# Where the 1/rms of the up projection is multiplied in a fused two-layer decoder, and how the 22 inner tiles are split into three blocks

## The chip, the cores and the metric

The kernel runs on one core of one Trainium2 chip. Its time is the device time of one execution in microseconds (us). The core has a matrix engine (PE, TensorE; PEld is its weight load), a vector engine (DVE), an activation engine (ACT), a general engine (POOL) and a queue engine (SP) that here issues the weight transfers. Each engine works through its own list of instructions in order and waits on semaphores for the others.

## What is computed

One inference step of a decoder with two layers over 576 tokens (512 of a prompt, 64 new ones), model width 1024. Each layer is "half a feed-forward block, a mixer, half a feed-forward block"; the first mixer is a gated linear recurrence, the second a windowed attention that reads keys and values computed between the layers. The part that the change touches is the feed-forward block (four of them, f = 0 to 3; D_FF = 22 * 128):

```python
def rms_norm(x, g):
    y = xf * lax.rsqrt(jnp.mean(xf * xf, axis=-1, keepdims=True) + EPS)
    return (y * g.astype(jnp.float32)).astype(x.dtype)

def swiglu(x, w_gu, w_down):
    gu = x @ w_gu
    return (jax.nn.silu(gu[..., :D_FF]) * gu[..., D_FF:]) @ w_down

x = x + 0.5 * swiglu(rms_norm(x, ...), ffn_w_gu, ffn_w_down)
...
kv = rms_norm(x, p['kv_norm']) @ p['w_kv']     # after the first layer
```

The factor 1/rms is one number per token, so it may be multiplied in anywhere behind a product: once for the gate (ahead of silu), and once for the up half, either on the inner tile or on the result of the down product.

## The kernel before

Everything lies with features on partitions and tokens along the row: x is 8 tiles of 128 x 576. Each float32 operand is split into a rounded part ("hi", made by ACT) and a rest ("lo", made by DVE), and each product is three passes of matmuls (hi*hi, hi*lo, lo*hi), so every weight tile costs one ACT and one DVE instruction before PE can use it.

**Pairs.** The gate and up weights of inner tile g (g counts through all four blocks, 0 to 87) form a "pair", computed as a 2x2 block product with seven instead of eight multiplications: products named P1, P4 (of the pair before), P2, P5, P6, P3, P7 in that order on PE, twelve matmuls each. Around them ACT copies partial sums out of PSUM (`snap_1`, `snap_5`, `snap_v1`, `snap_v2`) and DVE forms the sums of weights (`sum_x14`, `sum_x23`), the rests (`lo_a`, `lo_x12`, `lo_x43`, `lo_a22`), and of the pair before the gate (`gate_sum`, `gate_scaled`), and the hidden tile (`hidden`, `hid_lo`). The order on DVE is written out by hand in `window`; for the first three pairs of each feed-forward block it is `first_windows`, in which also the reciprocal `invert` stands. PE's P1 of pair g waits for `hid_made` of pair g-2, and P3 for `snap_5` of its own pair, which ACT reaches only behind `hid_hi` of the pair before (that one waits for `hid_made`).

**Blocks of tiles.** The 22 inner tiles are worked in three chunks, CHUNKS = (0,8), (8,16), (16,22). Behind each chunk stand eight "down jobs", one for each tile of x, that multiply the chunk's hidden tiles with the down weights: 48 matmuls for each job of 8 tiles, 36 for one of 6. DVE evacuates each job into x. For the first two chunks this takes two instructions: line 1530 multiplies the result in PSUM by -0.5/rms in place, line 1533 adds it to x. For the last chunk the hidden tiles are already multiplied by 1/rms (line 1449, in `hidden`), and one instruction (line 1533) does it.

**Between blocks.** The last chunk of f = 1 ends in `mixer_out`, where each evacuated tile of x is at once scaled, combined and split for the next feed-forward block (`x_t1`, `x_sums`, `x_lo`; line 1603 is the evacuation there). The weights of keys and values (w_kv, two jobs) are loaded early into the unused tiles 6 and 7 of act_hi and act_lo, free because the last chunk has 6 tiles, and are split at the end of `mixer_out`. f = 3 is entered by the same `mixer_out`, behind jobs of 8 tiles and without w_kv.

Of the kernel before, what the change touches and what calls it, by code (L numbers as in the profile page):

```python
# [7 lines left out]
ALU = mybir.AluOpType  # L8
# [3 lines left out]
P = 128  # L12
D_MODEL, SEQ, DEC_BATCH, DEC_SEQ = 1024, 512, 8, 8
NS = DEC_BATCH * DEC_SEQ
NT = SEQ + NS
HT = NT // 2
KD = D_MODEL // P
FT = 22
HF = FT // 2
# [32 lines left out]
A11, A12, A22, X1, X2, X4, X3 = range(7)  # L52
BW = 4 * P

CHUNKS = ((0, 8), (8, 16), (16, 22))
NORD = (0, 4, 1, 5, 2, 6, 3, 7)
STD_BLOCK = (0, 2, 5, 7)

# [47 lines left out]
def build(nc, A):  # L106

    base, KT, ACT_JOBS, RUNS = plan()
# [5 lines left out]
    kv_jobs = (base["kv"], base["kv"] + 1)  # L114
# [9 lines left out]
    with ExitStack() as ctx:  # L124
# [8 lines left out]
        x = sb("x", [P, KD, NT])  # L133
# [11 lines left out]
        rstd = sb("rstd", [P, NT])  # L145
# [39 lines left out]
        y = take(NT)  # L185
# [217 lines left out]

        def std_raw(j):
            if j in kv_jobs:
                return (act_hi_f, act_lo_f)[j - base["kv"]][:, 6 * NT:6 * NT + D_MODEL]
            at = BW * STD_BLOCK[slot_of[j]]
            return raw[:, at:at + KT[j] * P]

# [26 lines left out]
        def two(ap, n=2):  # L436
            return ap.rearrange("p (a n) -> p a n", a=n)
# [27 lines left out]
        def _(sp):  # L465
# [34 lines left out]
            def ffn(f):  # L500
                for c in range(len(CHUNKS)):
                    g0, g1, c0 = pairs_of(f, c)
                    for g in range(g0, g1):
                        if g > 0:
                            pair(g, g0, c0)
                        if f == 1 and c == 2 and g == g0 + 1:

                            sp.wait_ge(job_done, base["dn", 1, 1] + KD)
                            for i, j in enumerate(kv_jobs):
                                sp.dma_start(std_raw(j), A["w_kv"][i]).then_inc(kv_landed, 16)  # L510
                    for m in range(KD):
                        n = NORD[m]
                        a, b = (A["w_dn"][2 * KD * f + KD * i + n] for i in range(2))
                        parts = ((a[:, 0:8 * P],), (a[:, 8 * P:HF * P], b[:, 0:5 * P]), (b[:, 5 * P:HF * P],))[c]
                        std_job(c0 + m, parts, g1)

            def products(j0, rows):
# [435 lines left out]
        def _(act):  # L953
            def prep(c):

                if c in kv_jobs:
                    act.wait_ge(kv_landed, 32)
                else:
                    act.wait_ge(raw_landed[slot_of[c]], landed_at[c])
                if c >= 2:  # L960
                    act.wait_ge(job_done, c - 1)
                nc.scalar.activation(w_hi[:, c % 2, 0:KT[c] * P], std_raw(c), ACT.Copy).then_inc(hi_made, 1)  # L962
# [82 lines left out]

            def kv_hi(n):

                if n < 6:
                    act.wait_ge(job_done, base["kv"])
                else:  # L1050
                    act.wait_ge(lo_made, base["kv"] + 2)
                nc.scalar.activation(act_tile(act_hi, n), x[:, n, :], ACT.Copy,
                                     scale=params[:, MIX_GAIN[1], n:n + 1]).then_inc(xs_hi_made, 1)

# [313 lines left out]
        def _(dve):  # L1368
# [7 lines left out]
            def own(ins):  # L1376

                dve.wait_ge(dve_chain, mark(ins))
# [65 lines left out]
            def hidden(g):  # L1444
                dve.wait_ge(silu_made, g + 1)
                dve.wait_ge(c22_made, g + 1)
                if g % FT >= CHUNKS[2][0]:

                    own(nc.vector.tensor_tensor(y, y, rstd[:, :], ALU.mult))
                nc.vector.tensor_tensor(y[:, HT:NT], y[:, HT:NT], c22, ALU.mult)  # L1450
                dve.wait_ge(p4_done, g + 1)
                nc.vector.tensor_tensor(y[:, 0:HT], ps[:, bank_a(g), 0:HT], y[:, 0:HT], ALU.mult).then_inc(hid_made, 1)
# [54 lines left out]
            def ffn(f, s, stat_in, stat_out):  # L1507
                for c in range(len(CHUNKS)):
# [16 lines left out]
                    for m in range(KD):  # L1525
                        j, n = c0 + m, NORD[m]
                        acc = ps2(j % 2)
                        dve.wait_ge(job_done, j + 1)
                        if not last:
                            own(nc.vector.scalar_tensor_tensor(acc, acc, -0.5, two(rstd[:, :]), ALU.mult, ALU.mult))  # L1530
                        if j:
                            dve.wait_ge(dve_evac, evac(j - 1))
                        nc.vector.scalar_tensor_tensor(two(x[:, n, :]), acc, -0.5 if last else 1.0, two(x[:, n, :]),  # L1533
                                                       ALU.mult, ALU.add).then_inc(dve_evac, 1)
                        prep_next(j)
                        if last:
                            split_x(s, m, stat_out)
                        elif m == 5:
                            sum_x14(g1)
                            lo_a(g1)  # L1540
                            sum_x23(g1)
                        elif m == 6:
                            lo_x12(g1)
# [225 lines left out]
            def keys():  # L1769
# [5 lines left out]
                                                   ALU.subtract).then_inc(xs_ready, 1)  # L1775
                invert(3)
                dve.wait_ge(side_stored, 16 * 3)
                dve.wait_ge(job_done, j + 1)
                k_acc = ps2(2)
                for h in range(N_KV):  # L1780
# [330 lines left out]
```

## Time and profile before

| | us |
|---|---|
| median of three timed runs | 2001.24 (2000.2 to 2002.15) |
| the profiled execution | 2002.23 |
| its span, first to last instruction | 2000.4 |
| PE busy | 1956.7 (98%) |
| DVE busy | 1487.8 (74%) |
| ACT busy | 963.8 (48%) |
| mean granted TensorE clock | 0.994 |

PE is busy nearly all of the span, so what counts is where it waits; the share of DVE is a mean over stages that differ much. A timeline row gives start, duration, engine, line, operation, out<-in, shapes, and in square brackets how long the engine had been idle before and what ended that.

### The profile page before, as it was taken

How to read it: one execution, taken by the hardware profiler on the slowest of the kernel's cores; microseconds unless marked ns; L12 is line 12 of the kernel's file. 1: busy time of each engine (PE TensorE's matmuls, PEld its weight loads, DVE VectorE, ACT ScalarE, POOL GpSimd, SP SyncE). 2: the span in 40 equal slices, each digit the busy share in tenths (PEclk: the TensorE clock that was granted, in tenths of full speed). 3: DMA queues.
4: the chain of work that ended last, by engine and by line, in shares of the span. 5: the costliest groups of instructions: out<-in, count | busy, mean ns of one | idle time of the engine just before them, and what ended most of it. 6: DMA issues, size and time to landing. Idle time of an engine off the chain costs nothing.

```text
span 2000.4 us, 35086 instructions
## 1 busy us (share of the span) xinstructions
PE 1956.7 (98%) x14489; PEld 1930.4 (96%) x14489; DVE 1487.8 (74%) x2139; ACT 963.8 (48%) x1508; POOL 55.4 (3%) x80
## 2 busy tenths in 40 slices
PE   6999999999999999999999999999999999999998
PEld 6999999999999999999999999999988999999997
DVE  7957948778789848759789488496576797596684
ACT  7534524437756515425555245154365654253352
POOL 0000000002200000000000000000010000000000
PEclk9999999999999999999999999999999999999998
DMA  3222222222222312222212223123200122222221
GB/s 137 106 89 83 104 85 85 96 85 85 75 88 80 111 64 102 97 98 80 90 68 87 91 98 106 64 98 123 83 24 1 64 104 97 75 95 96 85 90 64
DMA packets 55152, 172.70 MB, mean 86 GB/s; under 512 B 6320, under 2 KB 12752, under 8 KB 54976
## 3 DMA queue, kind: packets, MB, share of 16 engines
q1 hardware_dynamic: 53200, 166.09, 23.9%
q0 software_dynamic: 784, 3.04, 0.5%
q8 instruction: 115, 1.88, 0.4%
q10 hardware_dynamic: 1008, 1.31, 0.2%
q14 instruction: 45, 0.37, 0.1%
HBM read 167.72 MB, written 3.69 MB: 86 GB/s over the span
## 4 chain that ended last, share of the span: by engine, by line
PE 90%; DVE 5%; ACT 3%; issue 2%; DMA 0%; DVEq 0%; ACTq 0%
PE ps L583 46%; PE ps L556 39%; PE ps L809 1%; PE ps L834 1%; PE ps L819 1%; DVE gw L1381 1%; ACT xs_hi L1121 1%; PE ps L914 0%; DVE gw_f L1677 0%; PE ps L682 0%; DVE xs_lo L1381 0%; ACT temp L1116 0%; DVE x L1603 0%; PE ps L690 0%; ACT gw L984 0%
## 5 line engine op out<-in xcount | busy, mean ns | idle before, releaser
L583 PE MATMUL ps<-xs_hi,gw 128*128 128x288 f32 x4928 | 998.4, 296 | 27.5 <-DVE gw L1381 15.9
L583 PEld LDWEIGHTS ps<-xs_hi,gw 128*128 128x128 f32 x4928 | 795.4, 188 | 32.8 <-DVE gw L1381 17.4
L583 PE MATMUL ps<-xs_lo,gw 128*128 128x288 f32 x2464 | 728.0, 295 | 0.0
L583 PEld LDWEIGHTS ps<-xs_lo,gw 128*128 128x128 f32 x2464 | 463.5, 188 | 0.3
L1381 DVE TENSOR_TENSOR gw<-raw,gw 128x1024 fp32r<-128x1024 f32 (+1 forms) x352 | 382.5, 1090 | 55.8 <-ACT gw L984 33.3
L556 PE MATMUL ps<-act_lo,w_hi 128*128 128x288 f32 x1664 | 356.2, 296 | 0.0
L556 PE MATMUL ps<-act_hi,w_hi 128*128 128x288 f32 x1664 | 355.9, 296 | 0.0
L556 PE MATMUL ps<-act_hi,w_lo 128*128 128x288 f32 x1664 | 355.9, 295 | 0.0
L962 ACT ACTIVATE w_hi<-raw 128x1024 fp32r<-128x1024 f32 (+1 forms) x140 | 141.2, 1009 | 369.8 <-PE ps L556 365.2
L556 PEld LDWEIGHTS ps<-act_hi,w_hi 128*128 128x128 f32 x1664 | 267.9, 189 | 0.1
L556 PEld LDWEIGHTS ps<-act_lo,w_hi 128*128 128x128 f32 x1664 | 268.0, 189 | 0.0
L556 PEld LDWEIGHTS ps<-act_hi,w_lo 128*128 128x128 f32 x1664 | 267.9, 189 | 0.0
L1381 DVE TENSOR_TENSOR w_lo<-raw,w_hi 128x1024 fp32r<-128x1024 f32 (+1 forms) x140 | 164.6, 1175 | 51.0 <-ACT w_hi L962 50.0
L1530 DVE SCALAR_TENSOR_TENSOR ps<-ps,rstd 128x576 f32<-128x576 f32 x64 | 49.1, 767 | 200.6 <-PE ps L556 200.6
L984 ACT ACTIVATE gw<-raw 128x1024 fp32r<-128x1024 f32 x88 | 93.3, 1060 | 86.3 <-DVE raw L1418 84.2
L973 ACT ACTIVATE gw<-raw 128x1024 fp32r<-128x1024 f32 x88 | 93.1, 1058 | 61.3 <-PE ps L583 61.3
L1411 DVE TENSOR_TENSOR raw<-raw 128x1024 f32<-128x1024 f32 x88 | 107.2, 1219 | 0.0
L556 PE MATMUL ps<-xs_hi,w_hi 128*128 128x256 f32 (+2 forms) x448 | 97.8, 300 | 3.1 <-ACT gw_f L1226 3.1
L1533 DVE SCALAR_TENSOR_TENSOR x<-ps,x 128x576 f32<-128x576 f32 x88 | 66.7, 758 | 43.8 <-PE ps L556 37.1
L556 PE MATMUL ps<-xs_lo,w_hi 128*128 128x256 f32 (+2 forms) x448 | 97.1, 299 | 0.0
L556 PE MATMUL ps<-xs_hi,w_lo 128*128 128x256 f32 (+2 forms) x448 | 96.8, 298 | 0.0
L990 ACT ACTIVATE gw<-raw 128x1024 fp32r<-128x1024 f32 x88 | 92.5, 1051 | 0.0
(212 smaller groups left out, 1951.1 us busy)
## 6 DMA issues: line engine op xcount, KB each, us to landing
raw<-w_gu SPq DMA_DIRECT2D x176, 512.0 KB, 4.1
raw<-w_dn SPq DMA_DIRECT2D x32, 512.0 KB, 3.6
raw<-w_dn SPq DMA_DIRECT2D x32, 384.0 KB, 3.2
raw<-w_dn SPq DMA_DIRECT2D x32, 320.0 KB, 3.2
raw<-w_rec SPq DMA_DIRECT2D x20, 512.0 KB, 3.3
raw<-w_dn SPq DMA_DIRECT2D x32, 192.0 KB, 2.4
raw<-w_out SPq DMA_DIRECT2D x8, 512.0 KB, 3.3
raw<-w_q SPq DMA_DIRECT2D x8, 512.0 KB, 3.4
```

The lines of the kernel that those rows point to most:

```text
L556: ins = nc.tensor.matmul(ps[:, 2 * slot + c, 0:width], wv(a, w, kw), halves(b, o, width), start=first and n == 0, stop=last and n == 2)
L583: ins = nc.tensor.matmul(ps[:, bank, 0:HT], gv(wt, w)[:, 0, p * P:(p + 1) * P], xb(xt, p, b)[:, 0, :], start=start and i == n == 0, stop=s ...
L809: ins = nc.tensor.matmul(ps[:, b0 + b // 2, c:c + hi - lo], q, kdup[p:p + 64, g, lo:hi], start=True, stop=True)
L819: ins = nc.tensor.transpose(ps[:, 6 + t // 4, (t % 4) * P:(t % 4 + 1) * P], prob[h % 2][:, (t + 1) * P:(t + 2) * P], ident[:, :])
L962: nc.scalar.activation(w_hi[:, c % 2, 0:KT[c] * P], std_raw(c), ACT.Copy).then_inc(hi_made, 1)
L973: nc.scalar.activation(gv(g_hi, A11, 2), pair_raw(g, R_A11, 2), ACT.Copy).then_inc(a_hi_made, 1)
L984: nc.scalar.activation(gv(g_hi, X1, 2), pair_raw(g, R_X1, 2, 3), ACT.Copy).then_inc(x12_hi_made, 1)
L990: nc.scalar.activation(gv(g_hi, X4, 2), pair_raw(g, R_A21, 2, 3), ACT.Copy).then_inc(x43_hi_made, 1)
L1381: nc.vector.tensor_tensor(out, a, b, ALU.subtract).then_inc(made, 1)
L1411: nc.vector.tensor_tensor(pair_raw(g, R_X1, 2), pair_raw(g, R_A21).broadcast_to([P, 2, BW]), pair_raw(g, R_A22, 2), ALU.add).then_inc(x14_ ...
L1530: own(nc.vector.scalar_tensor_tensor(acc, acc, -0.5, two(rstd[:, :]), ALU.mult, ALU.mult))
L1533: nc.vector.scalar_tensor_tensor(two(x[:, n, :]), acc, -0.5 if last else 1.0, two(x[:, n, :]), ALU.mult, ALU.add).then_inc(dve_evac, 1)
```

## The change

- The chunks become (0,6), (6,14), (14,22): the first has 6 tiles, the last 8.
- `hidden` multiplies y by 1/rms in every window, 88 times instead of 24.
- The down results of all chunks are evacuated by one instruction; line 1530 goes (64 instructions).
- The last chunk now fills act_hi and act_lo, so w_kv is loaded into `keep`, where there is room for one of the two: the second is loaded when the first has been split. `prep` waits for each alone, `keys` waits until both are split before it writes `keep`, and `kv_hi` needs no other wait for tiles 6 and 7.
- The two parts in which the middle chunk's down weights are loaded become 5 and 3 tiles instead of 3 and 5.

```diff
-CHUNKS = ((0, 8), (8, 16), (16, 22))
+CHUNKS = ((0, 6), (6, 14), (14, 22))
...
             if j in kv_jobs:
-                return (act_hi_f, act_lo_f)[j - base["kv"]][:, 6 * NT:6 * NT + D_MODEL]
+                return keep[:, 0:D_MODEL]
...
                         if f == 1 and c == 2 and g == g0 + 1:
-                            sp.wait_ge(job_done, base["dn", 1, 1] + KD)
-                            for i, j in enumerate(kv_jobs):
-                                sp.dma_start(std_raw(j), A["w_kv"][i]).then_inc(kv_landed, 16)
+                            sp.wait_ge(side_stored, 16 * 3)
+                            sp.dma_start(keep[:, 0:D_MODEL], A["w_kv"][0]).then_inc(kv_landed, 16)
+                        if g == 2 * FT + 1:
+                            sp.wait_ge(lo_made, base["kv"] + 1)
+                            sp.dma_start(keep[:, 0:D_MODEL], A["w_kv"][1]).then_inc(kv_landed, 16)
...
-                        parts = ((a[:, 0:8 * P],), (a[:, 8 * P:HF * P], b[:, 0:5 * P]), (b[:, 5 * P:HF * P],))[c]
+                        parts = ((a[:, 0:6 * P],), (a[:, 6 * P:HF * P], b[:, 0:3 * P]), (b[:, 3 * P:HF * P],))[c]
...
                 if c in kv_jobs:
-                    act.wait_ge(kv_landed, 32)
+                    act.wait_ge(kv_landed, 16 * (c - base["kv"] + 1))
...
-                if n < 6:
-                    act.wait_ge(job_done, base["kv"])
-                else:
-                    act.wait_ge(lo_made, base["kv"] + 2)
+                act.wait_ge(job_done, base["kv"])
...
-                if g % FT >= CHUNKS[2][0]:
-
-                    own(nc.vector.tensor_tensor(y, y, rstd[:, :], ALU.mult))
+
+                own(nc.vector.tensor_tensor(y, y, rstd[:, :], ALU.mult))
...
-                        if not last:
-                            own(nc.vector.scalar_tensor_tensor(acc, acc, -0.5, two(rstd[:, :]), ALU.mult, ALU.mult))
                         if j:
                             dve.wait_ge(dve_evac, evac(j - 1))
-                        nc.vector.scalar_tensor_tensor(two(x[:, n, :]), acc, -0.5 if last else 1.0, two(x[:, n, :]),
+                        nc.vector.scalar_tensor_tensor(two(x[:, n, :]), acc, -0.5, two(x[:, n, :]),
...
                 dve.wait_ge(side_stored, 16 * 3)
+                dve.wait_ge(lo_made, j + 2)
```

How the instructions stand, at the three places that the prediction speaks of. Lines below the first edits carry numbers lower by 1 to 4 in the changed kernel.

DVE in the first windows of f = 0, before: from the gate of pair 0 (`gate_scaled`) through `lo_x43` of pair 1 and `hidden` of pair 0 (y, in temp) to the weights of pair 2.

```order
L1437 TENSOR_TENSOR temp<-temp,rstd 128x576
L1381 TENSOR_TENSOR gw<-raw,gw 128x1024
L1450 TENSOR_TENSOR temp<-temp 128x288
L1452 TENSOR_TENSOR temp<-ps,temp 128x288
L1381 TENSOR_TENSOR gw<-raw,gw 128x512
L1411 TENSOR_TENSOR raw<-raw 128x1024
L1381 TENSOR_TENSOR act_lo<-temp,act_hi 128x576
```

The same stretch of DVE now:

```order
L1436 TENSOR_TENSOR temp<-temp,rstd 128x576
L1380 TENSOR_TENSOR gw<-raw,gw 128x1024
L1447 TENSOR_TENSOR temp<-temp,rstd 128x576
L1448 TENSOR_TENSOR temp<-temp 128x288
L1450 TENSOR_TENSOR temp<-ps,temp 128x288
L1380 TENSOR_TENSOR gw<-raw,gw 128x512
L1410 TENSOR_TENSOR raw<-raw 128x1024
L1380 TENSOR_TENSOR act_lo<-temp,act_hi 128x576
```

One multiplication (L1447) has come in ahead of the hidden tile's two products; the rest stands as before.

DVE at the end of the down jobs behind the first chunk of f = 0, before: the evacuations of jobs 5, 6 and 7, with the weights of the next chunk's first pair between them.

```order
L1530 SCALAR_TENSOR_TENSOR ps<-ps,rstd 128x2x288
L1533 SCALAR_TENSOR_TENSOR x<-ps,x 128x576
L1381 TENSOR_TENSOR w_lo<-raw,w_hi 128x1024
L1411 TENSOR_TENSOR raw<-raw 128x1024
L1381 TENSOR_TENSOR gw<-raw,gw 128x1024
L1418 TENSOR_TENSOR raw<-raw 128x512
L1421 TENSOR_TENSOR raw<-raw 128x512
L1530 SCALAR_TENSOR_TENSOR ps<-ps,rstd 128x2x288
L1533 SCALAR_TENSOR_TENSOR x<-ps,x 128x576
L1381 TENSOR_TENSOR gw<-raw,gw 128x1024
```

And now:

```order
L1529 SCALAR_TENSOR_TENSOR x<-ps,x 128x576
L1380 TENSOR_TENSOR w_lo<-raw,w_hi 128x768
L1410 TENSOR_TENSOR raw<-raw 128x1024
L1380 TENSOR_TENSOR gw<-raw,gw 128x1024
L1417 TENSOR_TENSOR raw<-raw 128x512
L1420 TENSOR_TENSOR raw<-raw 128x512
L1529 SCALAR_TENSOR_TENSOR x<-ps,x 128x576
L1380 TENSOR_TENSOR gw<-raw,gw 128x1024
```

The multiplication in PSUM is gone from each job, and the weight split is of 6 tiles instead of 8.

SP around the last chunk of f = 1, before (x counts equal transfers in a row):

```order
L472 DMA raw<-w_gu 128x1024 x4
L510 DMA act_hi_f<-w_kv 128x1024
L510 DMA act_lo_f<-w_kv 128x1024
L472 DMA raw<-w_gu 128x1024 x8
L497 DMA raw<-w_dn 128x768 x8
L472 DMA raw<-w_gu 128x1024 x16
```

And now:

```order
L472 DMA raw<-w_gu 128x1024 x4
L509 DMA keep<-w_kv 128x1024
L472 DMA raw<-w_gu 128x1024 x12
L497 DMA raw<-w_dn 128x1024 x8
L472 DMA raw<-w_gu 128x1024 x4
L512 DMA keep<-w_kv 128x1024
L472 DMA raw<-w_gu 128x1024 x8
```

The second half of w_kv has moved behind the down weights of the chunk and behind the weights of the first two pairs of f = 2.

## Rows read from the trace of the kernel before

**Rows 1.** The page's costliest groups: the line that goes, count, busy us and mean ns.

```profile
L1530 DVE SCALAR_TENSOR_TENSOR ps<-ps,rstd 128x576 f32<-128x576 f32 x64 | 49.1, 767 | 200.6 <-PE ps L556 200.6
```

**Rows 2.** What PE waited for in the span: total us, times, longest.

```profile
PE ps L583 <- ACT temp L1018: 6.1, 4, 1.5
PE ps L583 <- DVE xs_lo L1381: 4.2, 5, 1.6
...
PE ps L583 <- DVE temp L1452: 1.1, 4, 0.3
```

**Rows 3.** Timeline, DVE, last chunk of f = 0: `lo_x43` to `lo_x43`, one window.

```profile
323.46 1.23 DVE L1381 TENSOR_TENSOR gw<-raw,gw 128x1024 fp32r<-128x1024 f32 x1 [0.51 <-ACT gw L990]
...
325.16 0.76 DVE L1449 TENSOR_TENSOR temp<-temp,rstd 128x576 f32<-128x576 f32 x1
325.95 0.46 DVE L1450 TENSOR_TENSOR temp<-temp 128x288 f32<-128x288 f32 x1
...
334.65 1.22 DVE L1381 TENSOR_TENSOR gw<-raw,gw 128x1024 fp32r<-128x1024 f32 x1
```

**Rows 4.** The chain of waits: pairs of the middle chunk of f = 1 on PE.

```profile
749.12 87.89 PE ps L583 x660
```

**Rows 5.** Timeline, DVE, first windows of f = 0.

```profile
47.76 0.46 DVE L1450 TENSOR_TENSOR temp<-temp 128x288 f32<-128x288 f32 x1 [1.86 <-ACT temp L1000]
...
55.32 1.22 DVE L1381 TENSOR_TENSOR gw<-raw,gw 128x1024 fp32r<-128x1024 f32 x1
...
57.38 0.45 DVE L1452 TENSOR_TENSOR temp<-ps,temp 128x288 f32<-128x288 f32 x1
...
65.70 1.22 DVE L1381 TENSOR_TENSOR gw<-raw,gw 128x1024 fp32r<-128x1024 f32 x1
```

**Rows 6.** Timeline, ACT, there: `hid_hi` of pair 1, `snap_5` of pair 2.

```profile
57.87 0.68 ACT L1006 ACTIVATE act_hi<-temp 128x576 fp32r<-128x576 f32 x1 [0.28 <-DVE temp L1452]
58.46 0.39 ACT L1018 ACTIVATE temp<-ps 128x288 f32<-128x288 f32 x1
```

**Rows 7.** Timeline, PE, there: its first and its last wait.

```profile
48.73 0.37 PE L583 MATMUL ps<-xs_hi,gw 128*128 128x288 f32 x1 [0.27 <-DVE temp L1452]
...
58.99 0.37 PE L583 MATMUL ps<-xs_hi,gw 128*128 128x288 f32 x1 [1.55 <-ACT temp L1018]
```

**Rows 8.** Timeline, PE and DVE, f = 1 into f = 2.

```profile
995.05 0.29 PE L583 MATMUL ps<-xs_hi,gw 128*128 128x288 f32 x1
...
999.00 0.75 DVE L1603 SCALAR_TENSOR_TENSOR x<-ps,x 128x576 f32<-128x576 f32 x1
...
1002.51 0.40 PE L583 MATMUL ps<-xs_hi,gw 128*128 128x288 f32 x1 [0.85 <-DVE xs_lo L1381]
1004.11 0.40 PE L583 MATMUL ps<-xs_hi,gw 128*128 128x288 f32 x1 [0.93 <-DVE xs_lo L1381]
```

**Rows 9.** The chain, f = 1 into f = 2: P6, then P3.

```profile
1004.11 2.91 PE ps L583 x12
...
1008.52 3.19 PE ps L583 x24
```

**Rows 10.** The chain, into f = 3: last evacuation, P6, then P3.

```profile
1593.60 0.77 DVE x L1603
...
1598.85 1.86 PE ps L583 x12
...
1601.68 4.38 PE ps L583 x33
```

**Rows 11.** Windows: us, busy us (x) of PE, PEld, DVE, ACT, POOL, PEclk, DMA share, GB/s.

```profile
1004.40:1007.80 3.40, 3.40 (x15) 3.10 (x15) 3.40 (x5) 2.96 (x6) 0.00 (x0) 0.52 0.00 0
...
536.80:540.20 3.40, 3.40 (x16) 3.40 (x15) 0.00 (x0) 1.58 (x3) 1.47 (x1) 0.52 0.21 86
```

**Rows 12.** Timeline, PE: the wait just before the second of these.

```profile
536.49 0.55 PE L556 MATMUL ps<-xs_hi,w_hi 128*128 128x300 f32 x2 [2.42 <-ACT gw_f L1226]
```

**Rows 13.** Transfers of the second half of w_kv: KB, us from issue to landing.

```profile
act_lo_f<-w_kv SPq DMA_DIRECT2D x1, 512.0 KB, 4.1
```

## The prediction

> **What bounds the kernel now.** PE does. I read the page first, then what PE waited for, then the timeline around each of those waits, then stretches with the granted clock. What PE waited for [rows 2] names three places inside or beside the feed-forward blocks. Four times, 1.5 us each, P3 of the third pair waits for ACT's copy at line 1018. Four times, 0.3 us each, P1 of the same pair waits for the hidden tile (line 1452). And most of the 4.2 us at xs_lo is at the passage from f = 1 to f = 2 [rows 8]. In all other windows PE does not wait: a middle chunk runs 660 matmuls in 87.89 us [rows 4], so a pair of 84 takes 84 * 87.89 / 660 = 11.19 us. The evacuations of line 1530 [rows 1] are not on PE's path: DVE had been idle for 200.6 us before them, waiting for PE.
>
> **What goes.** Line 1530, 64 times 767 ns, 49.1 us of DVE, worth nothing in PE time: a job of 6 tiles takes PE 36 matmuls, 36 * 0.133 = 4.8 us by the rate of [rows 4], and DVE needs one evacuation (0.77) and one split (under 1.22). The one crowded place is job 5 of a chunk, behind which the weights of the next pair are formed. Its list there is about 0.8 + 1.0 + 1.2 + 1.2 + 1.4 = 5.6 us, which runs 0.8 over a job of 4.8 us, but the two jobs behind it have no split, so it is caught up before the next chunk's P1. Price 0; without that cover it would be 0.8 us once in each of four blocks.
>
> **What comes in.** Line 1449 in 64 more windows. One costs 325.95 - 325.16 = 0.79 us of DVE's sequence [rows 3]. In the long run it is covered, but with nothing left: the last chunk already runs with it, and there DVE goes from one lo_x43 to the next in 334.65 - 323.46 = 11.19 us with hardly a gap [rows 3]. The other way round, a window without it takes 65.70 - 55.32 = 10.38 us when DVE is late [rows 5], and 10.38 + 0.79 = 11.17. That is PE's 11.19 within the resolution. So a DVE that is on time stays on time, and a DVE that is late stays late instead of catching up 0.8 us a window. In the middle and last chunks it starts on time, or (f = 0, middle chunk, behind the constants of the recurrence) about as late as before. Price there 0; if the window were 0.05 us over PE's, 17 such windows in each of four blocks would cost up to 3.4 us.
>
> In **first_windows** it is on the path, twice. First, hidden of pair 0 begins only at 47.76, when ACT's silu is done, and P1 of pair 2 then starts at 48.73 after a wait of 0.27 [rows 5, 7]. The multiplication must stand between silu and line 1450, so this wait becomes 0.27 + 0.79 = 1.06. From there to pair 2's P3 DVE has no gap, so everything moves with it. Second, hidden of pair 1 (line 1452 at 57.38) releases hid_hi at 57.87, that lets ACT go on to snap_5 at 58.46, and this releases P3 at 58.99 [rows 5 to 7]; with its own multiplication this is another 0.79 later, and the wait becomes 1.55 + 0.79 = 2.34. Sum 1.58 for each block, 4 * 1.58 = **+6.3 us**. Windows behind it stand at the edge of the same wait and, by 11.17 against 11.19, add nothing.
>
> **The passage f = 1 to f = 2.** Before, PE begins P1 at 995.05, when the last job is through, but DVE evacuates that job only at 999.00 [rows 8]: mixer_out costs DVE more for each tile than the 4.8 us of a job of 6. The chunk now has jobs of 8 tiles, 48 * 0.133 = 6.4 us, and that case is in the trace at the entry of f = 3: there the evacuation starts at 1593.60 as PE goes on, and P6 starts 5.25 us after it [rows 10], against 1004.11 - 995.05 = 9.06 here [rows 8]. From P6 to P3 it is 1008.52 - 1004.11 = 4.41 here and 1601.68 - 1598.85 = 2.83 there [rows 9, 10]; the difference is a stretch at half clock, 0.52 of full, that follows the waits here and not there [rows 11]. So 3.8 + 1.6 = 5.4 can go. Not all does: the split of the second half of w_kv stands ahead of lo_x43, one instruction of at most 1.2 us [rows 3], and P3 will wait for part of it. Between 0 and 1.2 I take 0.7, about the middle, since nothing in the rows says how much of it P3 has to spare. **-4.7 us**. The second w_kv transfer starts when the first is split, in the course of the last job, by my estimate 2 us before its end. It takes 4.1 us [rows 13], so it lands 2 us behind that end, and ACT comes to it only behind the last parts of x, shortly before P6, which starts 5.25 us behind it [rows 10]. Slack some 2 us, price 0.
>
> **The clock.** A wait of 2.42 us [rows 12] was followed by a stretch at a granted clock of 0.52, the 1.2 GHz level [rows 11]. So were the waits of 0.85 and 0.93 us at the passage [rows 8], 1.8 together. The four waits of 1.5 us [rows 2] were followed by no such stretch. The wait at P3 will be 2.3 us, in four places, near the 2.42. A stretch costs 4.41 - 2.83 = 1.6 us [rows 9, 10]. The bounds are 0 and 4 of them, 0 to 6.3 us; since two sums of waits smaller or equal did it and 1.5 did not, I take 3: **+4.8 us**.
>
> The Trainium skill (TensorE: Matmul & The Clock Gate, "Why this matters for your kernels") says that throughput drops are avoided if there are no idle gaps over about 3 us between bursts. By that rule none of the four waits would cost clock, and the sum would be +1.6 instead of +6.4. The trace speaks against it, with a wait of 2.42 us in front of a half-clock stretch [rows 11, 12]; I go by the trace and keep the rule as a rival.
>
> **Sum.** 6.3 - 4.7 + 4.8 = +6.4 us. The profiled execution took 2002.23 us, 1.8 around its span of 2000.4; the changed kernel's would take 2008.6. The median of the runs was 2001.24, so the forecast is 2001.24 + 6.4 = **2007.6 us**, with 2 to 4 stretches instead of 3 it is 2006.0 to 2009.2.
>
> **Rivals.**
> - *The waits grow and the clock holds.* The waits at P1 and P3 grow by 1.58 a block, the passage gains, but at most one of the four waits drops the clock: 2001.24 + 6.3 - 4.7 = 2002.9, with one stretch 2004.5. For it: four of four waits of 1.5 did nothing. Against: 2.3 is nearer to 2.42 than to 1.5. This is also the skill's case. Not slower by what can be told. Chance 0.24.
> - *The multiplication finds room in first_windows.* If PE's waits there did not grow because DVE could do it while it waits (it is idle for 1.86 us before line 1450, [rows 5]), only the passage would count: 2001.24 - 4.7 = 1996.5, **faster**. It decides on whether silu's result is needed; the code multiplies y after silu, in place, so the idle time lies ahead of it. Chance 0.05.
> - *DVE becomes the bound of the windows.* If a window with the multiplication takes 11.24 and not 11.19, the first chunk's late windows, and those of the other chunks once their slack of 1 to 2 us is used up, add up to 3.4 us: 2011. The 11.19 of [rows 3] stands close to it. Chance 0.06.
> - *The second w_kv transfer comes late.* It now hangs on the split of the first. If it took 4 us more than 4.1, ACT, DVE and then P3 would wait some 2 us: 2009.6. Against: no transfers of pairs are due just then. Chance 0.05.
> - The forecast itself: chance 0.60.
>
> **How the numbers follow.** A measurement of this kernel can tell about 0.2%, 4.0 us, from no change, so "same" is 1997.2 to 2005.2. Slower: forecast 0.60, of which I leave 0.02 for sums that end below 2005.2, DVE as the bound 0.06, late transfer 0.05, together 0.69. Same: the clock holds, 0.24, and that 0.02, together 0.26. Faster: 0.05. The range goes from 2002.5, just under the rival in which the clock holds, to 2010.5; outside it are the faster case, the top of the DVE case, and mis-sized terms.
>
> **What would show it.** In the profile after, PE's waits for line 1452's successor should be four of about 1.1 us and those for ACT's copy at line 1018 (its successor) four of about 2.3. Right behind most of the latter a stretch should show PEclk near 0.5, as [rows 11] do. At the passage into f = 2 the evacuation should follow the last job at once, the waits of 0.85 and 0.93 [rows 8] should go, one of about 0.5 stay, and P3 should show a new short wait for gw. A middle chunk's 660 matmuls should again take 87.9 us. The forecast is wrong if the waits at P3 stay at 1.5, if PE waits inside middle or last chunks, or if the clock stays at 1.0 behind waits of 2.3.

## The result: 4.9 us slower, and the profile after

| | before | changed |
|---|---|---|
| median, us | 2001.99 (7 runs, 2000.2 to 2002.35) | 2006.91 (7 runs, 2005.82 to 2009.02) |
| the profiled execution, us | 2002.23 | 2005.82 |
| its span, us | 2000.4 | 2004.0 |
| PE busy, us | 1956.7 | 1955.3 |
| DVE busy, us | 1487.8 | 1486.6 |
| mean granted TensorE clock | 0.994 | 0.995 |

The ratio is 1.0024, with a 95% interval of 1.0014 to 1.0033: +4.9 us, between 2.8 and 6.6. The forecast was 2007.6, +6.4. Half of the nearness of the time itself is luck: the forecast started from a median of three runs, 2001.24, and seven runs gave 2001.99. The difference was put 1.5 us too high.

PE and DVE do about as much work as before, so the loss is in waits. The page's groups for the evacuation and, among the groups by line, the multiplication (count, busy us, mean ns, idle time before and what ended it):

```profile
L1529 DVE SCALAR_TENSOR_TENSOR x<-ps,x 128x576 f32<-128x576 f32 x88 | 66.7, 758 | 253.3 <-PE ps L558 246.6
```

```profile
L1447 DVE TENSOR_TENSOR temp<-temp,rstd 128x576 f32<-128x576 f32 x88 | 66.8, 759 | 18.8 <-ACT temp L1002 11.4
```

The 64 instructions of [rows 1] have gone, the multiplication stands 88 times instead of 24 at 759 ns. On DVE that is 49.1 us less against 64 * 0.759 = 48.6 more: even. What differs is where they stand. The removed ones had DVE idle ahead of them, as line 1529 still has (253.3 us, nearly all for PE). The multiplications have 11.4 us of waiting for ACT's silu (line 1002) ahead of them, and where DVE waits for its operand, an instruction more behind that wait makes everything behind it later by its whole length.

What PE waited for in the changed kernel (total us, times, longest), beside [rows 2]:

```profile
PE ps L585 <- ACT temp L1020: 9.9, 5, 2.3
PE ps L585 <- DVE temp L1450: 4.2, 4, 1.1
...
PE ps L585 <- DVE xs_lo L1380: 1.2, 3, 0.5
```

Three things changed. P3's wait for ACT's copy went from 1.5 to 2.3 us in each block, and there is a fifth one. P1's wait for the hidden tile went from 0.3 to 1.1. The waits for xs_lo shrank from 4.2 to 1.2 us, since the passage into f = 2 got better. The same two waits in f = 0, on the timeline of PE, to be laid beside [rows 7]:

```profile
49.45 0.37 PE L585 MATMUL ps<-xs_hi,gw 128*128 128x288 f32 x1 [1.06 <-DVE temp L1450]
...
60.51 0.37 PE L585 MATMUL ps<-xs_hi,gw 128*128 128x288 f32 x1 [2.33 <-ACT temp L1020]
```

And DVE's side of the second one, which answers to [rows 5]: the multiplication of pair 1 and the two products of its hidden tile.

```profile
57.73 0.76 DVE L1447 TENSOR_TENSOR temp<-temp,rstd 128x576 f32<-128x576 f32 x1
58.52 0.46 DVE L1448 TENSOR_TENSOR temp<-temp 128x288 f32<-128x288 f32 x1
58.90 0.45 DVE L1450 TENSOR_TENSOR temp<-ps,temp 128x288 f32<-128x288 f32 x1
```

Line 1450 is at 58.90, where its predecessor was at 57.38: 1.52 later. Two multiplications are 1.58, and this execution had begun 0.08 sooner (its line 1447 starts at 47.68, where line 1450 of before started at 47.76).

The passage from f = 1 to f = 2, PE and DVE, beside [rows 8]:

```profile
998.02 0.29 PE L585 MATMUL ps<-xs_hi,gw 128*128 128x288 f32 x1
...
998.23 0.76 DVE L1599 SCALAR_TENSOR_TENSOR x<-ps,x 128x576 f32<-128x576 f32 x1
...
1003.34 0.40 PE L585 MATMUL ps<-xs_hi,gw 128*128 128x288 f32 x1 [0.37 <-DVE xs_lo L1380]
...
1006.28 0.40 PE L585 MATMUL ps<-xs_hi,gw 128*128 128x288 f32 x1
...
1009.98 0.50 PE L558 MATMUL ps<-act_hi,w_hi 128*128 128x288 f32 x2 [0.25 <-DVE act_lo L1769]
```

DVE now evacuates the last job 0.2 us after PE has finished it, where it was 4.0 us behind. P6 starts 5.32 us after PE went on (before: 9.06). From P6 to the first matmul of P3 it is 2.94 us on the timeline. The 4.41 of [rows 9] is read from the chain, where P3 begins later; on the timeline it was 1008.14 - 1004.11 = 4.03:

```profile
1008.14 0.51 PE L583 MATMUL ps<-xs_hi,gw 128*128 128x288 f32 x1
```

A small wait of 0.25 has come in ahead of the keys' first job.

Where the 3.6 us between the two spans lie, by the starts of the same PE instruction in both traces:

| stretch | before | changed | difference | what is in it |
|---|---|---|---|---|
| start to P3 of pair 2, f = 0 | 58.99 | 60.51 | +1.52 | both waits |
| to the mixer's first wait for gw_f | 391.12 | 390.62 | -0.50 | middle chunk of f = 0, see below |
| to P6 of f = 1 | 159.15 | 158.03 | -1.12 | [rows 11]'s second half-clock stretch is not there; a wait of 0.36 is new |
| to P3 of pair 24, f = 1 | 27.74 | 29.31 | +1.57 | both waits |
| to the end of f = 1's last job | 358.05 | 359.55 | +1.50 | a half-clock stretch |
| to the keys' first job | 16.49 | 11.96 | -4.53 | the passage |
| to P3 of pair 46, f = 2 | 34.36 | 36.31 | +1.95 | both waits; the keys' two jobs take 0.4 more |
| to the attention's first wait for gw_f | 417.70 | 418.47 | +0.77 | a wait at pair 47, shown as 0.56 |
| to P3 of pair 68, f = 3 | 162.99 | 164.59 | +1.60 | both waits |
| to the end | 373.81 | 374.65 | +0.84 | a half-clock stretch; the last one begins later |

The -0.50 is in the middle chunk of f = 0, and it is line 1530's. Before, the chain of what PE was bound by ran through the evacuation of the last job ahead of it:

```profile
171.13 0.78 DVE ps L1530
...
171.93 0.76 DVE x L1533
...
177.54 5.05 PE ps L583 x36
```

Now it stays on PE:

```profile
137.44 17.57 PE ps L585 x132
```

Only there DVE has 18 short instructions (the constants of the recurrence) between the last evacuation and the weights of the next pair, so the 0.8 us of line 1530 made PE late. From its first matmul to the one behind it the chunk took 88.6 us and takes 88.1; the middle chunks of the other three blocks take 87.9 in both kernels. The runs below agree: 88.1 in every one that evacuates the first chunk in one step and leaves its middle chunk as here (the old chunks and the two tiles without among them), 88.6 and 88.9 in the two that evacuate it in two (the new chunks alone, the first chunk plain).

The 0.4 us of the keys are spread over the 96 matmuls of their two jobs, 12.48 us before and 12.86 now. They are 12.48 in both profiles with the old chunks and the old place of w_kv, and 12.85 or 12.86 in the eight others. Why these matmuls are slower is not shown.

### The profile page after: what moved, and what is told of

Read it like the earlier page. It is cut to its first block, busy times and chain, and to the rows that moved or that the text cites. A ratio compares the mean times of both kernels' runs of the same rounds, so it can differ in the third digit from the quotient of the medians.

```text
span 2004.0 us, 35087 instructions
## 1 busy us (share of the span) xinstructions
PE 1955.3 (98%) x14489; PEld 1929.7 (96%) x14489; DVE 1486.6 (74%) x2139; ACT 963.6 (48%) x1508; POOL 55.3 (3%) x80
## 4 chain that ended last, share of the span: by engine, by line
PE 90%; DVE 5%; ACT 3%; issue 2%; DMA 0%; DVEq 0%; ACTq 0%
PE ps L585 46%; PE ps L558 39%; PE ps L811 1%; PE ps L836 1%; DVE gw L1380 1%; PE ps L821 1%; PE ps L916 0%; DVE gw_f L1673 0%; DVE temp L1447 0%; PE ps L684 0%; ACT gw L986 0%; DVE w_lo L1380 0%; DMA x<-xT 0%; ACT L1002 0%; ACT xs_hi L1120 0%
## 5 line engine op out<-in xcount | busy, mean ns | idle before, releaser
L1529 DVE SCALAR_TENSOR_TENSOR x<-ps,x 128x576 f32<-128x576 f32 x88 | 66.7, 758 | 253.3 <-PE ps L558 246.6
L1008 ACT ACTIVATE act_hi<-temp 128x576 fp32r<-128x576 f32 x88 | 59.6, 678 | 48.9 <-DVE temp L1450 48.9
```

Source lines behind the costliest of these rows:

```text
L1008: nc.scalar.activation(act_tile(act_hi, tile), y, ACT.Copy).then_inc(hid_hi_made, 1)
L1529: nc.vector.scalar_tensor_tensor(two(x[:, n, :]), acc, -0.5, two(x[:, n, :]), ALU.mult, ALU.add).then_inc(dve_evac, 1)
```

## The experiments

The first four ran together on one chip, where the kernel before had a median of 2002.08 us (27 runs). The last four ran together on another, with 2002.35 (16 runs).

### The old chunks with all multiplications

The kernel before, with line 1449 in all windows and the evacuation in one step; chunks and w_kv stay as they were.

```diff
-                if g % FT >= CHUNKS[2][0]:
-                    own(nc.vector.tensor_tensor(y, y, rstd[:, :], ALU.mult))
+                own(nc.vector.tensor_tensor(y, y, rstd[:, :], ALU.mult))
...
-                        if not last:
-                            own(nc.vector.scalar_tensor_tensor(acc, acc, -0.5, two(rstd[:, :]), ALU.mult, ALU.mult))
```

> The kernel before with only the multiplication moved: y times 1/rms in all 88 windows, one instruction for each evacuation, the chunks still 8, 8 and 6. My theory (the multiplication lies on PE's path in the first windows alone: 1.58 us a block in the waits at P1 and P3, and some of the four longer waits at P3 drop the clock): 2002.0 + 6.3 + 0.6 at pair 47 + 2 or 3 half-clock stretches of 1.6, so 2012 (2010.5 to 2013.5), the passage into f = 2 as slow as before. Rival A (the loss comes from the smaller first chunk, the multiplication is hidden): within 1 us of 2002. Rival B (DVE bounds the windows): over 2015, with waits of PE inside middle chunks.

Measured: 2013.56 us (5 runs, 2011.61 to 2014.5), ratio 1.0059 (1.0047 to 1.0072), +11.5 us. What PE waited for:

```profile
PE ps L583 <- ACT temp L1018: 9.3, 4, 2.3
PE ps L583 <- DVE temp L1451: 4.2, 4, 1.1
PE ps L583 <- DVE xs_lo L1381: 4.2, 5, 1.5
```

The four pairs of waits are those of the changed kernel, the passage is that of before (4.2 us at xs_lo). So the waits come with the multiplication and not with the chunks. The windows just behind the four waits of 2.3 (columns as in [rows 11]: PEclk is the number behind POOL's, third from the end):

```profile
61.50:64.90 3.40, 3.40 (x26) 3.40 (x27) 3.37 (x5) 0.54 (x2) 0.00 (x0) 1.00 0.83 308
641.00:644.40 3.40, 3.40 (x16) 3.40 (x16) 3.37 (x5) 0.63 (x1) 0.00 (x0) 0.51 0.82 286
1053.80:1057.20 3.40, 3.40 (x17) 3.40 (x16) 2.97 (x5) 1.06 (x1) 0.00 (x0) 0.52 0.68 264
1637.50:1640.90 3.40, 2.85 (x12) 2.88 (x13) 3.40 (x4) 0.71 (x3) 0.00 (x0) 0.52 0.72 253
```

Three of four were followed by the half clock: 6.3 + 3 * 1.6 = 11.1, beside the 11.5 measured. The profiled execution, at 2014.5, the longest of the five, has a further stretch in the attention. The median lies just above the expected 2010.5 to 2013.5, and the expected wait at pair 47 did not come; more on that below.

### The new chunks alone

The changed kernel, with the multiplication in the last chunk only and two steps of evacuation in the others.

```diff
+                if g % FT >= CHUNKS[2][0]:
-                own(nc.vector.tensor_tensor(y, y, rstd[:, :], ALU.mult))
+                    own(nc.vector.tensor_tensor(y, y, rstd[:, :], ALU.mult))
...
+                        if not last:
+                            own(nc.vector.scalar_tensor_tensor(acc, acc, -0.5, two(rstd[:, :]), ALU.mult, ALU.mult))
```

> The changed kernel with the multiplication taken back: chunks 6, 8, 8 and w_kv through keep, but y multiplied in the last chunk only and two instructions for each evacuation of the others. My theory: the gain at the passage stands alone, 2002.0 - 4.7 = 1997.3, at most one half-clock stretch more or less (1995.5 to 1999); waits at P1 0.27 and at P3 1.5 us. Rival A (the chunks cost the time): 2006 or more. Rival C (the evacuation in one step gives part of the time, so that taking it back costs): 1999 to 2002.

Measured: 1997.87 us (11 runs, 1995.17 to 1999.87), ratio 0.9979 (0.997 to 0.9988), -4.2 us. It is the fastest kernel here.

```profile
PE ps L585 <- ACT temp L1020: 6.1, 4, 1.5
...
PE ps L585 <- DVE xs_lo L1380: 1.2, 3, 0.5
PE ps L585 <- DVE temp L1451: 1.1, 4, 0.3
```

The waits at P1 and P3 are back at 0.3 and 1.5, the passage stays as in the changed kernel. The two halves of the change are opposite in sign. They add up to 11.5 - 4.2 = +7.3, against +4.9 and +5.7 (below) for both at once. The rest is within what the intervals allow.

### The first chunk plain, the others multiplied

As the changed kernel, but the first chunk of each block without the multiplication and with two steps of evacuation.

```diff
+                if g % FT >= CHUNKS[1][0]:
-                own(nc.vector.tensor_tensor(y, y, rstd[:, :], ALU.mult))
+                    own(nc.vector.tensor_tensor(y, y, rstd[:, :], ALU.mult))
...
+                        if c == 0:
+                            own(nc.vector.scalar_tensor_tensor(acc, acc, -0.5, two(rstd[:, :]), ALU.mult, ALU.mult))
```

> The changed kernel with the multiplication taken back in the first chunk of each block alone (and its evacuation in two steps); it stays in the middle and last chunks. My theory (only the first windows matter): the same as with it taken back in the middle chunk too, 1997.3 (1995.5 to 1999). Rival B (the window with the multiplication is longer than PE's pair): later by up to 4 * 7 * 0.05 = 1.4 us and waits of PE inside the middle chunks.

Measured: 1998.81 us (11 runs, 1997.62 to 2000.66), ratio 0.9989 (0.998 to 0.9998).

```profile
PE ps L585 <- ACT temp L1020: 6.3, 5, 1.5
...
PE ps L585 <- DVE temp L1451: 1.1, 4, 0.3
```

The fifth wait is one of 0.17 us in the middle chunk of f = 0, which takes 88.9 us instead of 88.6. Apart from these 0.3 us, 32 multiplications in the middle chunks cost PE nothing, as the prediction had it. The profiled executions of this kernel and of the one above took 1998.03 and 1998.1.

### Two tiles without the multiplication

The changed kernel, but the first two inner tiles of each block (8 of 88) are left without 1/rms altogether. This leaves out a part of the computation.

```diff
+                if g % FT >= 2:
-                own(nc.vector.tensor_tensor(y, y, rstd[:, :], ALU.mult))
+                    own(nc.vector.tensor_tensor(y, y, rstd[:, :], ALU.mult))
```

> The changed kernel without the multiplication in pairs 0 and 1 of each block, 8 of 88; these 8 hidden tiles are left without their factor 1/rms, all else stands. My theory: all of the loss lies in these 8: waits at P1 back to 0.27 and at P3 to 1.55, no half clock there, the time 1997.3 (1995.5 to 1999). Rival B (the loss comes from 64 multiplications that wear DVE's slack down): at most 8/64 of it goes, so about 2006.

Measured: 1998.21 us (11 runs, 1997.09 to 1999.32), ratio 0.9982 (0.9974 to 0.9991).

```profile
PE ps L585 <- ACT temp L1020: 6.7, 5, 1.5
...
PE ps L585 <- DVE temp L1451: 1.1, 4, 0.3
```

Eighty multiplications of 88 stand, and the time is that of the kernel with 24, to 0.3 us. So nearly the whole cost hangs on the eight in pairs 0 and 1 of each block. The fifth wait, 0.56 us, is at pair 47, as in the changed kernel; what it costs is about what one-step evacuation gives back in f = 0.

### The changed kernel again

No edit: the same kernel, on the chip of the three below.

> The changed kernel once more, unchanged, on the chip and in the rounds of the three below. The four waits of 2.3 us before the third projection job of pair 2 and the four of 1.06 us before the first, which the first profile showed, come again by any theory, since they follow from the order of VectorE's instructions. What is open is how many of the four are followed by a stretch at the half clock (1.2 GHz): two of four in the first profile, three of four with the old chunks. Theory (the same wait is followed by it in some executions and not in others): a number between one and four, not the same places as in the first profile. Rival (the place decides): again the ones of the second and the last f, and those alone. Time 2006 to 2008 us.

Measured: 2008.04 us (8 runs, 2006.33 to 2009.4), ratio 1.0027 (1.0018 to 1.0037), +5.7. The eight waits of pair 2 and the one at pair 47 are the same to 0.01 us. (A wait of 1.03 us at 30.31 is new, but there is no half-clock stretch at 21 us as in the first profile, and PE begins pair 2 at 49.49 instead of 49.45.) The windows behind the four waits of 2.3 in the first profile of the changed kernel:

```profile
61.00:64.40 3.40, 3.40 (x28) 3.40 (x27) 3.18 (x5) 0.88 (x1) 0.00 (x0) 1.00 0.80 304
638.80:642.20 3.40, 3.40 (x18) 3.40 (x17) 3.35 (x5) 0.71 (x1) 0.00 (x0) 0.55 0.87 301
1046.50:1050.00 3.50, 3.50 (x28) 3.50 (x28) 3.46 (x5) 0.70 (x1) 0.00 (x0) 1.00 0.78 297
1629.30:1632.70 3.40, 3.35 (x15) 3.38 (x16) 3.37 (x5) 0.54 (x2) 0.00 (x0) 0.54 0.85 299
```

and in this one:

```profile
60.50:63.90 3.40, 3.35 (x15) 3.38 (x16) 3.37 (x5) 0.55 (x2) 0.00 (x0) 0.54 0.85 304
640.30:643.70 3.40, 3.40 (x17) 3.40 (x16) 3.32 (x5) 0.74 (x1) 0.00 (x0) 0.53 0.87 305
1047.80:1051.20 3.40, 3.40 (x26) 3.40 (x27) 3.37 (x5) 0.54 (x2) 0.00 (x0) 1.00 0.86 301
1630.90:1634.30 3.40, 3.40 (x26) 3.40 (x27) 3.37 (x5) 0.54 (x2) 0.00 (x0) 1.00 0.86 307
```

Two of four both times, but not the same two: f = 1 and f = 3, then f = 0 and f = 1. In the first row of the two fences PE does the same work after the same wait, 28 matmuls in 3.4 us at 1.00 and 15 at 0.54 (the first window begins 0.5 us behind the wait, the other with its end). So the theory stands: behind the same wait the clock falls in one execution and not in the next.

### The kept values moved

The changed kernel, with `keep_values` (two copies, 0.8 us) taken out of the window of pair 46 in f = 2 and put into the down jobs.

```diff
-                        if g == 2 * FT + 2:
-                            keep_values()
...
+                        if f == 2 and c == 0 and m == 1:
+                            keep_values()
```

> The two copies that keep the values (0.8 us of VectorE together) leave the window of pair 47 in f=2 for the down jobs of the next chunk. Theory: PE's wait of 0.56 us before the third projection job of pair 47 in f=2, which my prediction did not have, comes from these copies, because a window that is full cannot take them any more; it goes, and every other wait stays: 0.6 us less than the changed kernel, about 2006.3 us. Rival: the wait has another cause (the restart of the chain of the chunk) and stays at 0.5 to 0.6 us: no change, and the copies cost PE a new wait in the down jobs.

Measured: 2008.51 us (7 runs, 2005.71 to 2008.78), ratio 1.0028 (1.0017 to 1.0039), beside 2008.04 for the changed kernel. In the changed kernel PE waits at pair 47 (first row, PE), behind a window of DVE with two copies more (second and third):

```profile
1058.26 0.37 PE L585 MATMUL ps<-xs_hi,gw 128*128 128x288 f32 x1 [0.56 <-ACT temp L1020]
```

```profile
1051.54 0.68 DVE L1789 COPY keep<-ps 128x512 f32<-128x512 f32 x1
1052.14 0.27 DVE L1790 COPY keep<-ps 64x128 f32<-64x128 f32 x1
```

And what PE waited for with the copies moved:

```profile
PE ps L585 <- ACT temp L1020: 9.3, 4, 2.3
PE ps L585 <- DVE temp L1450: 4.2, 4, 1.1
```

Four waits instead of five, and no new one in the down jobs: the cause of the wait is shown. From P3 of pair 46 to the attention's first wait PE takes 417.67 us here, 418.47 in the changed kernel and 417.70 before, so the wait shown as 0.56 cost the whole 0.8 of the two copies. The times can't show it: their spread is 3 us, and the expected 2006.3 did not come out in the median.

### One more instruction in the middle chunks

The changed kernel, with a second multiplication, whose result nothing uses, in the eight windows of the middle chunk of each block.

```diff
                 own(nc.vector.tensor_tensor(y, y, rstd[:, :], ALU.mult))
+                if CHUNKS[1][0] <= g % FT < CHUNKS[1][1]:
+                    own(nc.vector.tensor_tensor(sq[:, 1, :], y, rstd[:, :], ALU.mult))
```

> One more instruction of the shape of the added multiplication (1152 elements, its result is used by nothing, 0.79 us) in each of the eight windows of the middle chunk of every f, where the changed kernel has one multiplication already. Theory (the sequence of VectorE fills the window of 11.19 us with one multiplication, so that a second has no room): the window takes 11.97 us, 0.78 more, in seven windows 5.5, less a head start of about 2.05 us that VectorE has before its snap is the last that PE waits for: 3.4 us per f, 14 us in all, 2020 us, and PE shows waits of 0.4 to 0.8 us in the later windows of the middle chunk of every f. Rival (VectorE is busy for only 10.6 of the 11.19 us, and the rest is room): 1 to 5 us at most, 2007 to 2012 us, and few waits of PE in these chunks.

Measured: 2023.5 us (4 runs, 2023.39 to 2025.58), ratio 1.0108 (1.0095 to 1.0121): 15.5 us over the changed kernel on this chip. PE's waits:

```profile
PE ps L585 <- ACT temp L1020: 21.5, 27, 2.3
```

One window of DVE in the middle chunk of f = 0, from `lo_x43` to `lo_x43`:

```profile
180.15 1.22 DVE L1380 TENSOR_TENSOR gw<-raw,gw 128x1024 fp32r<-128x1024 f32 x1
...
183.76 1.22 DVE L1380 TENSOR_TENSOR gw<-raw,gw 128x1024 fp32r<-128x1024 f32 x1 [0.40 <-ACT gw L986]
...
188.06 0.76 DVE L1447 TENSOR_TENSOR temp<-temp,rstd 128x576 f32<-128x576 f32 x1
188.85 0.76 DVE L1449 TENSOR_TENSOR sq<-temp,rstd 128x576 f32<-128x576 f32 x1
...
192.13 1.22 DVE L1380 TENSOR_TENSOR gw<-raw,gw 128x1024 fp32r<-128x1024 f32 x1
```

The window takes 192.13 - 180.15 = 11.98 us, as expected (11.97), and so does PE's pair. The 0.40 us of idle time in it are no room: DVE hands sums of weights to ACT and waits there for their rounded part, every window. There are 22 more waits, of 0.3 to 0.8 us, in seven windows of f = 0 and five of the other blocks, so the head start was worth one window in f = 0 and three elsewhere. The expected 3.4 us a block came out at 15.5 / 4 = 3.9; by the profiles the middle chunk grew by 5.6 us in f = 0 (93.7 instead of 88.1) and by 3.7 in each other block (91.6 instead of 87.9). The windows with one multiplication have no such waits, so they do fit. The rival, that DVE has 0.6 us of room in a window because it is busy for 10.6 of 11.19, is refuted.

### One more instruction in pair 1

The same additional instruction, in the window of pair 1 of each block only.

```diff
                 own(nc.vector.tensor_tensor(y, y, rstd[:, :], ALU.mult))
+                if g % FT == 1:
+                    own(nc.vector.tensor_tensor(sq[:, 1, :], y, rstd[:, :], ALU.mult))
```

> The cost at the place alone is doubled: the same additional instruction (0.79 us), in the window of pair 1 of every f only, ahead of the snap for pair 2's projections. Theory (each us that VectorE gets in this window is added to PE's waits at pair 2 in full): the wait before the third job goes from 2.34 to 3.13 us at each f, 4 x 0.79 = 3.2 us, and more of the four are followed by a stretch at half clock, 1.6 us each for one to two more: 2010 to 2013 us. Rival (part of the addition is covered there): the waits grow by less than 0.4 us each, and the time by less than 2 us. Second rival for the clock: the number of half-clock stretches behind these waits stays at two of four, and the time is 2010.

Measured: 2012.02 us (6 runs, 2007.97 to 2018.15), ratio 1.0054 (1.004 to 1.0068), 4.0 us over the changed kernel.

```profile
PE ps L585 <- ACT temp L1020: 12.5, 4, 3.1
```

The four waits are 3.13, 3.12, 3.09 and 3.13 us: each grew by its whole 0.79. In the profiled execution (2017.9, one of the two longest) all four were followed by the half clock, and in three it lasted longer. The windows behind the waits of f = 0 and f = 2:

```profile
61.00:64.40 3.40, 3.22 (x15) 3.25 (x16) 3.37 (x5) 0.54 (x3) 0.00 (x0) 0.58 0.82 296
61.00:67.80 6.80, 6.62 (x38) 6.65 (x39) 6.33 (x8) 2.79 (x6) 0.00 (x0) 0.75 0.43 154
...
1051.50:1058.30 6.80, 5.74 (x24) 5.77 (x25) 6.37 (x8) 2.27 (x4) 0.00 (x0) 0.50 0.41 157
```

Over 6.8 us the mean is 0.75 in f = 0, so half of the stretch, and 0.50 in f = 2, so all of it. In this kernel PE does not wait at pair 47, nor did it in the first experiment, and in both P3 of pair 46 had been followed by the half clock. Where it had not been and the first chunk was multiplied (the changed kernel twice, the two tiles without, the extra instruction in the middle chunks), the 0.56 was there, unless the copies had been moved. The likely reason is that DVE catches up while PE is slow, so that some of what the clock takes is given back at the next wait.

## Why the prediction was right

**Line 1530 for nothing: right, but for 0.5 us.** No wait came into the down jobs, and nearly all of the 49.1 us of DVE was worth nothing to PE. But the instruction behind the first chunk of f = 0 was on its path, which the prediction ruled out: it took "in all other windows PE does not wait" from the middle chunk of f = 1, 87.89 us, while that of f = 0 took 88.6. It did name the constants of the recurrence there, but not that DVE would now come to them 0.8 us sooner.

**The multiplication in the windows for nothing: right, with one gap.** The price was put at 0 because 10.38 + 0.79 = 11.17 just fits 11.19. With a second instruction the window went to 11.98 at once, so "with nothing left" was literally so. What this step missed is that one window holds more than the usual list: keep_values in f = 2. Before, the next windows could catch up those 0.8 us; a full window can't, and PE lost 0.8. The prediction's rows are of typical windows and of the first ones; an exception does not show in them.

**The first windows, +6.3: right.** Forecast 1.06 at P1 and 2.34 at P3 in each block; measured 1.06 four times, and 2.33, 2.33, 2.29, 2.34. Taking the multiplication out of pairs 0 and 1 alone takes both back, and doubling it in pair 1 adds the same again.

**The passage, -4.7: right, -4.5.** The evacuation follows the last job at once and P6 5.32 us after PE went on, where the entry of f = 3 had given 5.25. The step expected P3 to be held up by 0.7 us behind the split of w_kv. The second matmul of P3 starts 3.18 us behind P6, where into f = 3 it was 2.80, so 0.4 late; as much again is lost ahead of the keys' first job (its wait of 0.25), together 0.8. The wait at the passage that was to stay, about 0.5, is 0.37. The 4.41 - 2.83 = 1.6 that the step took for the half clock stands on the chain's figures; by the second matmul it is 4.38 - 2.80, the same. The chunks alone gave -4.2 (-6.0 to -2.4), which is the passage with the 0.4 that the keys' jobs take more. The second w_kv transfer, issued at 996.29, kept nobody waiting.

**The clock, +4.8: the mis-sized term.** The step took three stretches of four. In the five profiles with waits of 2.3 (the changed kernel twice, the old chunks, the kept values, the middle chunks) it was 2, 2, 3, 2 and 2: 11 of 20, so 2.2 stretches. And one cost 1.3 to 1.5 us instead of 1.6 (f = 3 from P3 to the norm behind it takes 361.13 with it and 359.79 without it, in the two profiles of the changed kernel), together some 3.1 us. The reason for the three ("two sums of waits smaller or equal did it and 1.5 did not") misreads its rows, since 2.42 is larger than 2.3 and only the sum of 1.8 is smaller, and it took what one execution showed at a place for a property of the place. The wait of 2.42 in the mixer [rows 12] was itself followed by it in 7 of 10 profiles, and in neither of the changed kernel's, which is why the first of these has 1.1 us back there, net of a new wait of 0.36. The count of 2.2 is of profiled executions, and these were not typical: the changed kernel's two took 1.1 and 1.5 us less than their medians, the kept values' 2.6 less. So the usual execution had about one stretch more in all; whether behind these four waits or in the mixer no profile shows. With the 0.8 of pair 47, the 0.5 of line 1530 and the 0.4 of the keys, which the prediction did not have, the sum is 6.3 + 0.8 - 4.5 + 3.1 - 0.5 + 0.4 = +5.6, beside +4.9 and +5.7 measured.

**The rivals.** "The clock holds" would have given 2002.9 to 2004.5; it is refuted by PEclk near 0.5 behind at least two of the four waits in every profile that has waits of 2.3 us. The forecast did err to that side. The rule of the Trainium skill behind it (TensorE: Matmul & The Clock Gate, "Why this matters for your kernels": no idle gaps over about 3 us between bursts) is too lenient here: waits of 2.3 us were followed by the 1.2 GHz level in 11 of 20 cases. That the multiplication finds room in the first windows is refuted by the waits. That DVE bounds the windows is refuted by the chunks of eight tiles, whose 660 matmuls take on PE's chain what they took before [rows 4], here the middle chunk of f = 1 again:

```profile
716.92 87.89 PE ps L585 x660
```

What stays open: why the matmuls of the keys are slower by 0.4 us, where the new wait of 0.36 in the mixer comes from, and what decides whether a wait of 2.3 us is followed by the half clock.

## What to carry to other kernels

An instruction's price is its place: 64 instructions of 0.77 us at a place where the engine waits for PE were worth 0.5 us together, and that at the one place where more work of DVE stood behind them; eight of 0.79 between ACT's result and PE's next operand cost over 6 us. So when work is moved to a step that recurs in every tile, look at the first tiles of a block, where the pipeline has no head start, and keep the old form there: the first chunk in two steps and the new chunks give 1998.8, the new chunks alone 1997.9 us. And compare an engine's list for a window, with its hand-offs, with PE's time, not its busy share: DVE was at 74% of the span, and one more instruction of 0.79 us in 32 windows made the kernel 15.5 us longer.

## What the runs showed of the hardware

- Behind an idle time of PE of 1.5 us the clock held 16 times of 16. Behind 2.3 us it fell to half 11 times of 20, behind 2.42 us 7 of 10, behind 3.1 us 4 of 4.
- It is not the place alone: the third projection job of f = 1 was followed by it 5 times of 5, that of f = 2 once, and in f = 0 and f = 3 the same kernel differs from one execution to the next. Much of the spread of 3 to 4 us between executions goes with it: the mean granted clock is on record for each execution, and in the second series of the changed kernel it is 0.995 at 2006.33 and 2006.52 us and 0.992 or 0.993 in the six from 2007.5 to 2009.4; with the extra instruction in pair 1 it is 0.995 at 2007.97 and 0.988 at 2017.9 and 2018.15.
- Such a stretch cost PE 1.3 to 1.5 us; behind 3.1 us it lasted twice as long in three of four.
- The length of the last wait is not all either: one of 1.25 us in the attention, 4 us behind one of 0.30, was followed by the half clock in 2 of 10 profiles (the old chunks and the extra instruction in pair 1), though it is below the 1.5 that never was. Another wait of 1.25 us, 13 us behind one of 0.30, was followed by it in none of 10. And at the start, where PE had begun at 13 us, waits of 1.85 to 2.88 us ending at about 20.5 us were followed by it in 9 of 10; they are not in the counts above.
